# Level masks made by GpSimd, head 0 copied out of PSUM ahead of two weight units, and the work of the first four heads moved ahead

**Trace summary.** The page is one execution under the profiler, slowest core; times in us unless marked ns, Lnnn a source line. Parts: engine busy times, 40 slices in busy tenths (PEclk is TensorE's granted clock), DMA queues, the critical chain, the costliest instruction groups (busy, mean ns, idle before and its releaser), DMA issues.

```text
span 494.6 us, 6635 instructions; the slowest of 8 cores (486.5 to 494.6 us)
## 1 busy us (share of the span) xinstructions
PE 479.0 (97%) x2480; PEld 401.0 (81%) x2480; DVE 335.5 (68%) x540; ACT 299.6 (61%) x472; POOL 55.5 (11%) x39
## 2 busy tenths in 40 slices
PE   8997999999899999999999999999999999999995
PEld 7784899788698888888888888888877677678884
DVE  2695799837645365679544365668665998787895
ACT  4774678534472445573435686875447967658764
POOL 0000000044640000067810000000000000000000
PEclk9997999999999999999999999999999999999999
DMA  7942155100130003200236555535529778645481
GB/s 215 289 144 87 44 173 174 38 0 1 45 127 1 0 1 105 67 0 1 79 114 238 193 175 182 213 129 193 168 69 301 254 245 260 211 145 197 153 299 59
DMA packets 21362, 66.64 MB, mean 135 GB/s; under 512 B 4051, under 2 KB 4435, under 8 KB 20947
## 3 DMA queue, kind: packets, MB, share of 16 engines
q1 hardware_dynamic: 21187, 66.22, 41.5%
q10 hardware_dynamic: 144, 0.01, 0.0%
HBM read 65.69 MB, written 0.52 MB: 134 GB/s over the span
## 4 chain that ended last, share of the span: by engine, by line
PE 74%; DVE 8%; SPq 7%; ACT 5%; issue 3%; DMA 2%; DVEq 0%; ACTq 0%
PE Z L440 15%; PE Z L442 14%; PE Z L441 14%; PE S L418 4%; PE Z L461 3%; PE Z L462 3%; PE Z L463 3%; SPq L859 3%; PE S L597 2%; DVE w_lo L1371 2%; PE S L617 2%; ACT w_hi L897 2%; SPq L836 2%; PE S L761 1%; PE S L777 1%
## 5 line engine op out<-in xcount | busy, mean ns | idle before, releaser
L1371 DVE TENSOR_TENSOR w_lo<-w_raw,w_hi 128x1024 fp32r<-128x1024 f32 x107 | 128.2, 1229 | 46.0 <-ACT w_hi L897 45.8
L897 ACT ACTIVATE w_hi<-w_raw 128x1024 fp32r<-128x1024 f32 x107 | 109.0, 1055 | 36.3 <-DMA w_raw<-in_a_in 16.5
L440 PE MATMUL Z<-w_hi,XS 128*128 128x512 f32 x192 | 78.6, 409 | 2.5 <-ACT VP L1005 2.0
L442 PE MATMUL Z<-w_hi,XS 128*128 128x512 f32 x192 | 75.0, 391 | 0.0
L441 PE MATMUL Z<-w_lo,XS 128*128 128x512 f32 x192 | 74.9, 390 | 0.0
L1993 POOL TENSOR_TENSOR E<-E,T 128x512 f32<-128x512 f32 x14 | 23.2, 1656 | 189.1 <-ACT E L1017 188.7
L440 PEld LDWEIGHTS Z<-w_hi,XS 128*128 128x128 f32 x192 | 36.2, 188 | 9.7 <-ACT VP L1005 2.4
L442 PEld LDWEIGHTS Z<-w_hi,XS 128*128 128x128 f32 x192 | 36.0, 188 | 7.8
L441 PEld LDWEIGHTS Z<-w_lo,XS 128*128 128x128 f32 x192 | 36.2, 188 | 6.5 <-issue 0.2
L440 PE MATMUL Z<-w_hi,MHI 128*128 128x512 f32 x64 | 28.0, 438 | 1.1 <-DVE w_lo L1371 1.1
L1498 DVE TENSOR_TENSOR E<-CW 128x512 f32<-128x512 f32 x28 | 26.0, 970 | 0.0
(11 more groups left out here) (303 smaller groups left out, 1066.5 us busy)
## 6 DMA issues: line engine op xcount, KB each, us to landing
w_raw<-in_a_in SPq DMA_DIRECT2D x39, 512.0 KB, 3.9
w_raw<-in_b_in SPq DMA_DIRECT2D x24, 512.0 KB, 4.5
w_raw<-in_mem_kv SPq DMA_DIRECT2D x16, 512.0 KB, 4.6
w_raw<-in_a_out SPq DMA_DIRECT2D x12, 512.0 KB, 4.1
w_raw<-in_b_out SPq DMA_DIRECT2D x12, 512.0 KB, 4.7
x_raw<-in_x SPq DMA_DIRECT2D x7, 512.0 KB, 14.1
w_raw<-in_kv SPq DMA_DIRECT2D x4, 512.0 KB, 6.3
MT<-in_memt SPq DMA_DIRECT2D x1, 1024.0 KB, 4.8
```

What stands on the lines that cost most here:

```text
L440: mm(bank(j), hi(k), wh, start=(n == 0), stop=False)
L442: ins = mm(bank(j), lo(k), wh, start=False, stop=end)
L897: A(w_hi[slot(u)][:, :, :], w_raw[slot(u)][:, :, :], ACT.Copy).then_inc(s_w_hi, 1)
L1371: TT(w_lo[slot(u)][:, :, :], w_raw[slot(u)][:, :, :], w_hi[slot(u)][:, :, :].bitcast(F32), ALU.subtract)\
```

**Starting point.**

| what | value |
|---|---|
| median time of 3 runs | 495.83 us |
| time of the profiled execution | 496.42 us |
| its span on the slowest core, core 5 | 494.6 us |
| spans of cores 0 to 7 | 486.5, 490.3, 493.6, 494.0, 490.4, 494.6, 487.7, 491.4 us |
| busy on core 5: PE, DVE, ACT, POOL | 479.0, 335.5, 299.6, 55.5 us |
| moved by DMA | 66.64 MB, mean 135 GB/s |

**Computes.**

```python
def rms_norm(x, g):
    y = x * lax.rsqrt(jnp.mean(x * x, axis=-1, keepdims=True) + NORM_EPS)
    return y * g

def hgrn2_mixer(q_pre, f_pre, i_in, lb, out_norm_g):
    # f = lb + (1-lb) sigmoid(f_pre); S_t = diag(f_t) S_{t-1} + (1-f_t) i_t^T; o_t = S_t^T silu(q_t)
    log_f = jnp.logaddexp(jnp.log(lb), jnp.log1p(-lb) + jax.nn.log_sigmoid(f_pre))
    k = (1.0 - lb) * jax.nn.sigmoid(-f_pre)
    q = jax.nn.silu(q_pre)
    ...                                    # over chunks, with cum = cumsum(log_f)
    inter = einsum('bhtk,bhkv->bhtv', q * exp(cum), state)
    decay = exp(where(causal, cum_t - cum_s, -inf))
    scores = einsum('bhtsk,bhsk->bhts', q * decay, k)
    intra = einsum('bhts,bhsv->bhtv', scores, v)

for layer in range(DEPTH):
    z = rms_norm(h, pre_norm_g[layer]) @ w_in[layer]      # q_pre, f_pre, i_in, g_main, mq, g_mem
    ...
    h = h + rms_norm(concat(o_main * silu(g_main), o_mem * silu(g_mem)) @ w_out[layer], post_norm_g[layer])
```

**Patch.** The eight mask loads are gone; GpSimd writes both mask tensors with 2 memsets and 28 selects of 128x64 in its idle time at the start. ScalarE copies head 0 out of PSUM after rounding units 4 and 5, and rounds units 6 and 7 after the token norms; VectorE follows. Unit 15 is rounded right after unit 14. In the v0 stage the diagonals, the levels and the copies of the values stand earlier, so that level 7 falls inside that stage, and VectorE completes units 16 and 17 after the second merge.

```diff
-        N_CONST = 8 + LEVELS - 1
+        N_CONST = 7
@@ tensor
-                    between = ({0: [level(0, 7)], 1: [state(0)], 3: [turned_values(0)], 4: [mix(0, 0)], 6: [mix(0, 1)]}, {},
+                    between = ({1: [state(0)], 3: [turned_values(0)], 4: [mix(0, 0)], 6: [mix(0, 1)]}, {},
...
-                        {3: [diagonal(0, 0), diagonal(0, 1)], 6: [kd_turn(3)]},
-                        {0: [level(0, 0)], 3: [level(0, 1)], 5: [level(0, 2)]},
-                        {0: [level(0, 3)], 2: [level(0, 4)], 5: [level(0, 5)], 7: [level(0, 6)]})
+                        {0: [diagonal(0, 0), diagonal(0, 1)], 2: [kd_turn(3)], 6: [level(0, 0)]},
+                        {0: [level(0, 1)], 2: [level(0, 2)], 5: [level(0, 3)], 7: [level(0, 4)]},
+                        {1: [level(0, 5)], 4: [level(0, 6)], 7: [level(0, 7)]})
@@ sync
-            sp.wait_ge(s_zero, 1)
-            for l in range(LEVELS - 1):
-                half = 1 << l
-                sp.dma_start(level_f[1][half:P, l, :], t["level"][0:P - half, l, :]).then_inc(s_const, 16)
-            for dst, src in ((level_f[0][:, :, :], t["level"]), (window[:, :], t["window"]), ...
+            for dst, src in ((window[:, :], t["window"]), ...
@@ scalar
-            w_high(4, 7)
+            w_high(4, 6)
             for half in range(2):
                 f_full(act, 0, half)
                 f_read(A(FE[0][:, half * HALF:(half + 1) * HALF], f_bank(0, half), ACT.Copy), 0, half)
-            w_high(7, 8)
             act.wait_ge(s_set, 2)
             token_rms(0)
             token_rms(1)
+            w_high(6, 8)
...
                     w_high(8 + 2 * i, 9 + 2 * i)
+                    if i == 3:
+                        w_high(15, 16)
                     f_decay(h)
...
-                    w_high(15, 16)
...
                 w_high(16 + 8 * b, 18 + 8 * b)
+                if b == 0:
+                    v_copy(b, 2)
+                    v_copy(b, 3)
                 level(b, 3)
                 level(b, 4)
-                v_copy(b, 2)
-                v_copy(b, 3)
-                for l in range(5, LEVELS):
-                    level(b, l)
-                v_copy(b, 4)
-                v_copy(b, 5)
+                if b:
+                    v_copy(b, 2)
+                    v_copy(b, 3)
+                level(b, 5)
+                if b == 0:
+                    v_copy(b, 4)
+                    v_copy(b, 5)
+                level(b, 6)
+                level(b, 7)
+                if b:
+                    v_copy(b, 4)
+                    v_copy(b, 5)
@@ vector
-            w_low(4, 8)
+            w_low(4, 6)
...
             COPY(flip[:, ::-1], ident[:, :]).then_inc(s_flip, 1)
+            dve.wait_ge(s_level_step, 2 + 4 * (LEVELS - 1))
             for w in range(2):
                 steps.add(COPY(level_mask[:, w], level_f[w][:, :, :]))
...
             f_scale(1)
+            w_low(6, 8)
...
                     w_low(8 + 2 * i, 9 + 2 * i)
+                    if i == 3:
+                        w_low(15, 16)
...
-                    w_low(15, 16)
...
-                w_low(16 + 8 * b, 18 + 8 * b)
+                if b:
+                    w_low(16 + 8 * b, 18 + 8 * b)
                 for l in range(LEVELS):
                     merge(b, l)
                     if l + 3 < LEVELS:
                         dif(b, l + 3)
                     if l == 5:
                         carry(b)
-                    if b == 0 and l == 0:
+                    if b == 0 and l == 1:
+                        w_low(16, 18)
+                    if b == 0 and l == 2:
                         q_gate(2)
                         q_gate(3)
@@ gpsimd
-            nc.gpsimd.memset(level_f[1][:, :, :], 0.0).then_inc(s_zero, 1)
+            steps = Steps(pool, s_level_step)
+            for w in range(2):
+                steps.add(nc.gpsimd.memset(level_f[w][:, :, :], 1.0))
+            for side_of in range(2):
+                steps.wait()
+                for w in range(2):
+                    for l in range(LEVELS - 1):
+                        half = 1 << l
+                        first = w * half
+                        blocks = level_f[w][:, l, :].rearrange("p (n i) -> p n i", i=half)
+                        base_, sign = (first + half - 1, -1) if side_of else (-first, 1)
+                        steps.add(nc.gpsimd.affine_select(out=blocks, in_=blocks, compare_op=ALU.is_ge, fill=0.0, base=base_,
+                                                          channel_multiplier=sign, pattern=[[-sign * 2 * half, P // (2 * half)], [0, half]]))
```

More of the change, by code:

```diff
@@ L285, in build @@
             sem(n) for n in ("s_ohi", "s_yss", "s_ybias", "s_yr", "s_h", "s_hr", "s_hn", "s_khi"))
-        s_zero, s_flip, s_carry = sem("s_zero"), sem("s_flip"), sem("s_carry")
+        s_level_step, s_flip, s_carry = sem("s_level_step"), sem("s_flip"), sem("s_carry")
         s_blo, s_kr, s_ktz0, s_qr, s_sneg, s_sexp = (sem(n) for n in ("s_blo", "s_kr", "s_ktz0", "s_qr", "s_sneg", "s_sexp"))
@@ L855, in _ @@
             load(5)
-            sp.wait_ge(s_zero, 1)
-            for l in range(LEVELS - 1):
-                half = 1 << l
-                sp.dma_start(level_f[1][half:P, l, :], t["level"][0:P - half, l, :]).then_inc(s_const, 16)
-            for dst, src in ((level_f[0][:, :, :], t["level"]), (window[:, :], t["window"]), (mem_col[:, :, :], t["memg"]),
+            for dst, src in ((window[:, :], t["window"]), (mem_col[:, :, :], t["memg"]),
                              (kv_col[:, :], t["kvg"]), (out_col[:, :], t["outg"]),
```

**Outcome.** The kernel now needs 0.8% less time.

The changed kernel took 492.5 us (median of 6 runs; two of the six, far above it with one die at a lower clock, are not in the ratio) against 496.23 us before in the same comparison: a ratio of 0.992, with a 95% interval of 0.9891 to 0.9948. That is 0.5% to 1.1% faster. The profiled execution took 492.4 us, 1.7 us above the span of its slowest core, now core 2 with 490.7 us (cores 0 to 7: 484.9, 488.7, 490.7, 486.0, 490.1, 484.7, 487.2, 484.9).

A forecast was written before the change was run, and what follows sets the result against it. TensorE was taken as the bound, the slowest core setting the time: core 2, 493.6 us, less 2.0 (value copies) and 0.5 (unit 15), near 491; measured time lies 1.8 above span; expected 491.8 us, range 488.5 to 494.8.

The forecast's parts named there:

- which core starts late is chance: Closing step of the forecast: the core with late first weights varies, so 491.8 us is expected; no size given.
- The 2.0 us for the value copies on every core: TensorE's wait at 126.71 us for copies of value blocks 2 and 3, claimed removed; core 2 shows it too.
- The wait for the sums of squares goes, and its clock with it: Core 5's 3.5 us TensorE wait before head 0's sums, claimed removed, plus some 2 us from full clock.
- Earlier unit 15 gives 0.5 us: Core 2's low-part wait at unit 15, the only one touched of three places, claimed to gain about 0.5 us.
- The slowest core sets the time, and it is one whose first weights come late: Core 2, 3.8 us lost at the start, claimed to end near 491 us; core 5 at about 487.
- The masks on GpSimd as the way to a slower kernel: At the start, 28 selects at 2 us each would hold VectorE until about 59 us: about 505 us; slower 0.06.

**Why the prediction was right, and where it was not.**

Forecast 491.8 us, range 488.5 to 494.8; measured 492.5 against 496.2, ratio 0.992 (0.9891 to 0.9948). The forecast's own terms add up to another number: core 2's 493.6, less 2.0 for the value copies and 0.5 for unit 15, plus 1.8 above the span, is 492.9 us. It was set 1.1 us lower because which core starts late is chance, and no row gave that step a size.

**The main cause.** The gain comes chiefly from one move: ScalarE copies value blocks 2 and 3 out of PSUM before levels 3 and 4. In the kernel before, both levels made ScalarE wait for VectorE (3.81 and 3.61 us), the copies stood behind them, and TensorE waited 2.0 us for the bank. With this move alone, one execution took 493.0 us where 19 of the kernel before had a median of 497.05 and a lowest of 493.88, and the v0 and f stages (values of heads 0 to 3, then f of heads 4 to 7) took 109.7 us together instead of 112.0, or 113.6 on some cores. With everything changed but the rest of the v0 stage, that is with the start, unit 15 and these copies, the ratio was 0.991 (0.9878 to 0.9942). With the whole v0 stage changed and nothing else it was 0.9928 (0.9906 to 0.995), that of the full change within its interval. With all of the change but the v0 stage it was 0.997 (0.9945 to 0.9995).

**The 2.0 us for the value copies on every core: right, but too small.** It was worth 2.2 to 2.3 us of stage time, and on some cores 1.6 us more, because TensorE fell to its lower clock level behind the wait (granted clock 0.72 over the 6 us behind it, matmuls 0.43 us apart instead of 0.23). Four kernels that kept the wait were profiled, 32 cores in all: 12 of them show a granted clock of 0.93 from 112 to 136 us and a stage longer by about 1.6 us, among them two of the eight before. In the four kernels without the wait all 32 show 1.00 there. The prediction counted the clock for the wait of the sums, where the page of core 5 showed it, and not for this wait, where core 5 did not have it. The Trainium skill, "TensorE: Matmul & The Clock Gate", section "What's actually happening", says that the clock has two levels and goes by how busy TensorE has been. The rows agree on two levels, 0.43 against 0.23 us; behind the same wait of 2.0 us the clock fell on 12 cores and stayed up on 20.

**The wait for the sums of squares goes, and its clock with it: right, with the clock too small and the cause only half right.** The wait was 3.5 us on core 5 and is on no core after; the four sums take 1.88 us instead of 3.75. The prediction put 2 us on the clock. From the first sum to the q stage core 5 took 16.4 us before and 13.6 after, 2.8 us less, where cores that had not waited took 13.6 us in both kernels. The prediction named the mask loads as the one cause and had the change remove both them and the order. With the order of the start alone, mask loads left in, no core waited for the sums either: the order is enough. Whether taking the mask loads away would be enough was not tried.

**Earlier unit 15 gives 0.5 us: wrong.** The prediction took the early rounding of unit 15 for a gain. After, TensorE still waits 0.5 us for a low part in v0, now that of unit 14. The step left out what the new start costs: VectorE completes units 6 and 7 (2.35 us) in front of the chain of head 0, and the low parts of the later units come 1.9 to 2.0 us later, counted from the start of the q stage. With the start alone TensorE waited 0.47 us for unit 14 and 1.31 us for unit 15, v0 grew by 1.6 us or more, q by 0.3, and the kernel gained nothing (ratio 1.002, 0.9994 to 1.0047). Moving unit 15 ahead only repairs that.

**The slowest core sets the time, and it is one whose first weights come late: right, with luck in the number.** Core 5 was forecast at 487 us and fell from 494.6 to 484.7, so it stopped mattering; of the 2.3 us that it came out lower, 1.1 lie behind the first output projection, where the change does nothing. Core 2 went from 493.6 to 490.7 (forecast near 491), and the time lay 1.7 us above the span. Up to the end of the f stage core 2 won 2.0 us: 2.2 in v0 and f, 0.1 at the start, less 0.3 in q. The other 1.0 us came behind the first output projection, where its waits for low parts fell from 1.9 to 1.2 us at places that the change does not touch. So the 0.5 us for unit 15, which did not come, was made up by chance.

**The masks on GpSimd as the way to a slower kernel: did not happen.** The 28 selects took 11.13 us on core 5, 0.4 us each instead of the 2 us feared, and were done at 12.9 us, long before VectorE asks for them at 38 us.

**What stays open.** How much of the 0.8% is the start with unit 15: its own ratio of 0.997 and the 0.9928 of the stage would make about 0.990 together, the full change measured 0.992, and the intervals overlap. The effect of GpSimd's masks without the new order was not tried. Why the clock fell on some cores behind the same wait and not on others is not known. The wait for a low part behind 370 us, 0.4 to 3.0 us, tends to be longer on cores that start late (core 2 before 1.9 us, core 5 0.6); its cause was not tried.

**What to carry to other kernels.**

Before moving work between engines, look for a short copy that stands on an in-order engine behind steps that wait for another engine, and move just that copy: it gave here what the reordering of the whole stage gave. Price a TensorE wait by more than its length (2.0 us of wait cost 2.2 us, and 1.6 more on some cores), and look at the granted clock behind it on every core, as the core whose page is printed may be one that escaped. When something is moved ahead of a chain, follow the chain to its end: 2.35 us put in front of it took back here all that the start had won, until unit 15 was moved too.

**What the runs showed of the hardware.**

- A wait of 2.0 us between two long busy stretches was enough for TensorE to fall to its lower clock level on 12 of 32 cores and not on the other 20, at the same place of the program. The waits for the sums went both ways too, and not by their length: behind 3.49 us core 5 before ran the four sums in 3.75 us (1.88 at the full clock), a core of the kernel with the v0 stage alone ran them in 1.95 us behind 3.25, and one of the kernel with the copies alone in 3.53 us behind 2.68.
- GpSimd's select of 128x64 f32 took 0.3 to 0.5 us (28 in 9.41 to 12.65 us over the eight cores), where products of 128x512 f32 on GpSimd in the kernel before took 1.3 to 1.7 us.
